# Second MLP of a two-layer decoder trunk: who rebuilds u's quadrants, where the norm's shift is added, and the order of loads and small operations around them

## Chip, cores and metric

One NeuronCore of a Trainium2 chip runs the whole program in one launch. The metric is the time of one execution on the device, in microseconds (us); lower is better.

## What is computed

The reference is a decoder trunk of two layers over 1024 tokens of width 1024, in float32. Cut to what matters here, layer 1 ends so (`h` is the residual stream, `ALPHA` is the DeepNorm factor):

```python
h = layer_norm(ALPHA * h + (1 + g_m) * y, ln_g[2], ln_b[2])      # norm 2: gain ln_g[2], shift ln_b[2]
u = modulate(h, sh_f, sc_f)                                      # h * (1 + sc_f) + sh_f
y = square(relu(u @ mlp_w_up[1])) @ mlp_w_down[1]                # 1024 -> 4096 -> 1024: the second MLP
h = layer_norm(ALPHA * h + (1 + g_f) * y, ln_g[3], ln_b[3])      # norm 3: the output
```

## The kernel before

**Precision.** Each float32 operand of a matmul is kept as two parts: `high`, a rounded copy (made by ScalarE), and `low`, the raw value less the high part (made by VectorE, or for a few weights by GpSimd). One product is three matmuls: high by high, high by low, low by high (lines 2627 to 2629).

**Engines.** TensorE is PE in the profile, VectorE is DVE, ScalarE is ACT, GpSimd is POOL, SyncE is SP. Every engine has one written-out order of instructions; semaphores (`wait_ge`, `then_inc`) join them. SyncE issues most transfers, in its own order.

**The second MLP** works in eight chunks of 512 hidden units.

- *Chunk 0* is plain (`mlp_chunk`). Eight up groups (24 matmuls each, hidden block f by half of the tokens, in the order `UP` = (0,0), (1,0), (0,1), (1,1), (2,0), (3,0), (2,1), (3,1)), then sixteen down groups (12 matmuls each, token tile t by half of the features). TensorE's third up group is the first that needs u of all eight token tiles (`ut_ready`, counted by `make_lo`, line 1876); the fifth needs the low part of weight block 118, and the down groups need six weight blocks (`low`, line 1592) and the low parts of the hidden values. PSUM banks for the groups form a ring of three, so TensorE can be two groups ahead of VectorE's additions to `resid` (line 2004).
- *Chunks 1 to 6* run in a hardware loop (`both_chunk`) and do both products by a scheme of seven half-size products on quadrants instead of eight: P7, P4, P2, P1, P6, P5, P3 for the up product (two groups of 12 matmuls each), then the same for the down product (four groups of 6 matmuls each). A chunk has 336 matmuls. Four of the seven up products need sums of u's quadrants, which are made once, during chunk 0's down groups. The low parts of u's quadrants lie in DRAM (`ulo_dram`) and are loaded again for each product into a ring of three places (`ring_load`, `ring_in`).
- *Chunk 7*, the last, does the up product on quadrants and the down product plainly (16 groups of 12 matmuls), with norm 3 beside it.

**Norm 2's affine.** `resid` holds the normalised rows. They are multiplied by ALPHA x gain (`lnrows[:, 0, :]`) and ALPHA x shift (`lnrows[:, 1, :]`) is added: for token tiles 0 to 3 by VectorE (`affine_turned`, lines 1964 and 1965, during chunk 0's up groups), for tiles 4 to 7 by GpSimd (lines 902 and 903).

**u's quadrants.** `u_whole` and `ulo` are the same memory: making the low part overwrites the raw u. So the raw quadrants are first rebuilt as high plus low, by GpSimd (line 908, one instruction of 128x2048 for each quadrant, the first two from up group 6 on, the others from up group 8 on). Then, one or two beside each down group d (`beside_first`), VectorE makes four sums (`u_sum`), ScalarE their high parts (line 1504), VectorE their low parts (`u_sum_low`, line 2553), ScalarE writes the high part in place (line 1509), and SyncE stores the low part to `ulo_dram`. The temporary places are `w_whole` 0, 1 and 6, 7 and `stage`. The rows `a21` and `a22` of chunk 1's up weights load into `w_whole` 6 and 7, which are free only after that; `a11` and `a12` load into `acc` and `scratch`. The up weights' own sums are `first_up_sum` (line 2373) to `fourth_up_sum` (line 2389), and `both_up_low` (line 2395) makes the low part of each product's weights.

**In chunks 1 to 7** a product's result of the last three slots (P6, P5, P3) shares a PSUM bank with the one before it, so TensorE waits for VectorE's `up_add` (line 2425), which takes the bank's content to `h_blocks`. Around P3 VectorE's order is: `up_add(4, ...)` twice, low part of P3's weights, low part of H11, `up_add(5, 0)`, low part of H12, `up_add(5, 1)`.

Of the kernel before, what the change touches and what calls it, by code (L numbers as in the profile page):

```python
# [312 lines left out]
def build(nc, stream, early, xt, x, consts, out):  # L313
# [8 lines left out]
    with ctx:  # L322
# [189 lines left out]
        sum_lo_stored = [sem(f"sum_lo_stored{n}") for n in range(4)]  # L512
# [124 lines left out]
        def spare(n):  # L637

            if n == 0:
                return stage[:].rearrange("p a (k n) -> p (a k) n", k=2)  # L640
            return w_whole[:, 6 * (n - 1):6 * (n - 1) + 2, :].rearrange("p a (k n) -> p (a k) n", k=2)

        SUM_PLACES = (("P7", (0, 1), None), ("P6", (1, 1), 2), ("P4", (1, 0), 1), ("P5", (0, 0), 0))
# [23 lines left out]
        def _(sp):  # L667
# [43 lines left out]
            up_row("a11", 0, 0)  # L711
            up_row("a12", 0, 0)
            for n, (product, where, tmp) in enumerate(SUM_PLACES):
                sp.wait_ge(u_sum_lo, n + 1)
                src = fr(quarter(ulo, *where)) if tmp is None else spare(tmp)
                sp.dma_start(ulo_dram[UPS.index(product)], src).then_inc(sum_lo_stored[n], 16)
# [11 lines left out]
            ring_load("P2")  # L728
            with sp.Fori(0, len(SEVEN)) as i:
# [50 lines left out]
        def _(pool):  # L780
# [137 lines left out]
            pool.wait_ge(group_done, both_start(FIRST["mlp1"], CHUNKS - 1) + 14)  # L918
            load_rows(3)

            def add_row(t):

                pool.wait_ge(scaled_out, t + 1)
                pool.tensor_tensor(resid[:, t, 0:D], resid[:, t, 0:D], lnrows[:, 1, :],
                                   ALU.add).then_inc(final_by_pool, 1)
# [8 lines left out]
        def _(act):  # L934
# [457 lines left out]
            def both_up(first, q, i, last=False):  # L1392
# [57 lines left out]
                both_up_hi(first, "P1", q, i, 4)  # L1450
                copy(2, 0, H11)
                copy(2, 1, H11)
                both_up_hi(first, "P6", q, i, 6)
                if last:
                    act.wait_ge(loads_used, N_STAGE + 4 * q + 4)
                    last_high(LAST_D_HI, B12, 6)
                    last_high(LAST_D_HI, B22, 6)
                squared(3, 0, H11)
                squared(3, 1, H11)
                both_up_hi(first, "P5", q, i, 8)  # L1460
                if last:
                    last_high(LAST_D_HI, B11, 8)
                    last_high(LAST_D_HI, B21, 8)
                squared(4, 0, H12)
                squared(4, 1, H12)
                both_up_hi(first, "P3", q, i, 10)
                if last:
                    last_high(LAST_H_HI, H11, 10)
# [66 lines left out]
        def _(v):  # L1535
# [1019 lines left out]
            def beside_first(d):  # L2555
# [9 lines left out]
                if 6 <= d <= 9:  # L2565
                    u_sum_low(d - 6)
# [745 lines left out]
```

## Time and profile before

| what | value |
|---|---|
| median of 3 runs | 2184.2 us (2183.64 to 2184.84) |
| the profiled execution: its time | 2181.93 us |
| the profiled execution: its span, first to last instruction | 2180.2 us |
| TensorE busy | 2105.5 us, 97% of the span |
| VectorE busy | 1508.2 us, 69% |
| ScalarE busy | 882.3 us, 40% |
| GpSimd busy | 297.5 us, 14% |
| mean granted TensorE clock | 0.993 |

The profile is of one execution. Busy time is the sum of an engine's instructions; a busy TensorE is not one at its peak, since matmuls overlap: one lasts 0.39 us and the next starts 0.23 us after it. The second MLP takes the stretch from 1496.8 us to the end.

### The profile page before, as it was taken

What the parts mean: (1) busy time and instruction counts of PE and PEld (TensorE: products, weight loads), DVE (VectorE), ACT (ScalarE), POOL (GpSimd) and SP (SyncE); (2) the same over time, 40 slices, a digit from 0 to 9 for tenths busy, and PEclk for the clock granted to TensorE, in tenths of its full rate; (3) what the DMA queues carried; (4) which work ended last, traced back from release to release, by engine and by line L of the source; (5) the groups of instructions that cost most, each with busy time, mean ns of one, the idle gap of its engine ahead of it and who ended that gap; (6) DMA issues with size and microseconds to landing.
All of it is one profiled execution on the core that took longest, in us unless ns stands there. A gap on an engine that the chain in (4) does not pass through costs nothing.

```text
span 2180.2 us, 28637 instructions
## 1 busy us (share of the span) xinstructions
PE 2105.5 (97%) x9816; PEld 1700.6 (78%) x9816; DVE 1508.2 (69%) x2332; ACT 882.3 (40%) x1525; POOL 297.5 (14%) x255
## 2 busy tenths in 40 slices
PE   6999999999999999999999999997799999999998
PEld 5888888878888888888887766676678888888876
DVE  7424666678677677677678566767878788778766
ACT  4201455162224234224247466545235434533542
POOL 0000220010011010010110022325301011011004
PEclk9999999999999999999999999998899999999999
DMA  7444643314323423323122101210364433533532
GB/s 293 138 105 126 123 119 112 111 31 134 118 77 105 123 69 115 110 78 121 58 97 92 47 20 39 69 49 20 116 230 156 172 117 135 202 125 110 189 106 97
DMA packets 77265, 242.67 MB, mean 111 GB/s; under 512 B 8368, under 2 KB 8544, under 8 KB 73216
## 3 DMA queue, kind: packets, MB, share of 16 engines
q1 hardware_dynamic: 67888, 217.08, 30.1%
q0 software_dynamic: 4944, 16.96, 3.7%
q10 hardware_dynamic: 4352, 7.56, 0.9%
q8 instruction: 50, 0.82, 0.2%
q14 instruction: 31, 0.25, 0.0%
HBM read 225.81 MB, written 15.76 MB: 111 GB/s over the span
## 4 chain that ended last, share of the span: by engine, by line
PE 82%; DVE 8%; ACT 3%; DMA 3%; issue 2%; SPq 1%; POOL 1%; ACTq 0%; DVEq 0%; POOLq 0%
PE ps L2627 25%; PE ps L2629 24%; PE ps L2628 24%; DMA stage<-in_stream 2%; PE ps L3092 1%; PE ps L3122 1%; PE ps L3106 1%; DVE ulo L1876 1%; DVE wlo L1592 1%; PE ps L2730 1%; DMA resid<-in_xt 1%; ACT whi L956 1%; DVE stage L1587 1%; PE ps L2871 1%; PE ps L2856 1%
## 5 line engine op out<-in xcount | busy, mean ns | idle before, releaser
L2629 PE MATMUL ps<-uhi,wlo 128*128 128x512 f32 x760 | 296.8, 391 | 0.0
L2627 PE MATMUL ps<-uhi,whi 128*128 128x512 f32 x704 | 277.2, 394 | 14.5 <-DVE ulo L1876 10.6
L2627 PE MATMUL ps<-whi,uhi 128*128 128x512 f32 x704 | 287.2, 408 | 2.6 <-ACT resid L1303 2.2
L2629 PE MATMUL ps<-whi,ulo 128*128 128x512 f32 x704 | 275.2, 391 | 0.0
L2628 PE MATMUL ps<-ulo,whi 128*128 128x512 f32 x704 | 275.2, 391 | 0.0
L2628 PE MATMUL ps<-wlo,uhi 128*128 128x512 f32 x704 | 274.6, 390 | 0.0
L2627 PEld LDWEIGHTS ps<-uhi,whi 128*128 128x128 f32 x704 | 132.8, 189 | 46.6 <-DVE ulo L1876 11.5
L2629 PEld LDWEIGHTS ps<-uhi,wlo 128*128 128x128 f32 x760 | 143.4, 189 | 30.2
L2627 PEld LDWEIGHTS ps<-whi,uhi 128*128 128x128 f32 x704 | 132.2, 188 | 38.6 <-issue 9.7
L2629 PEld LDWEIGHTS ps<-whi,ulo 128*128 128x128 f32 x704 | 132.1, 188 | 28.8
L2628 PEld LDWEIGHTS ps<-ulo,whi 128*128 128x128 f32 x704 | 132.9, 189 | 27.2
L2628 PEld LDWEIGHTS ps<-wlo,uhi 128*128 128x128 f32 x704 | 132.5, 188 | 25.0
L2091 DVE TENSOR_TENSOR resid<-ps,resid 128x512 f32<-128x512 f32 x168 | 112.6, 688 | 50.3 <-PE ps L2629 50.3
L956 ACT ACTIVATE whi<-stage 128x1024 fp32r<-128x1024 f32 x76 | 79.3, 1053 | 154.5 <-DMA stage<-in_stream 54.8
L1592 DVE TENSOR_TENSOR wlo<-stage,whi 128x1024 fp32r<-128x1024 f32 x76 | 92.9, 1231 | 64.9 <-ACT whi L956 64.5
L1554 DVE SCALAR_TENSOR_TENSOR acc<-stage,cs,acc 128x1024 f32<-128x1024 f32 x84 | 107.7, 1282 | 43.2 <-DMA stage<-in_stream 42.1
L2627 PE MATMUL ps<-whi,hhi 128*128 128x512 f32 x288 | 114.2, 397 | 13.5 <-DVE wlo L1592 11.9
L2455 DVE TENSOR_TENSOR resid<-ps,resid 128x512 f32<-128x512 f32 x168 | 109.1, 684 | 10.7 <-PE ps L2629 10.7
L1213 ACT ACTIVATE h_blocks<-ps 128x512 f32<-128x512 f32 x48 | 28.6, 596 | 209.9 <-PE ps L2629 209.8
L2628 PE MATMUL ps<-wlo,hhi 128*128 128x512 f32 x288 | 112.9, 392 | 0.0
L855 POOL TENSOR_TENSOR whi<-w_whole,wlo 128x1024 fp32r<-128x1024 f32 x12 | 28.9, 2410 | 496.3 <-DVE hhi L2055 486.2
L2629 PE MATMUL ps<-whi,hlo 128*128 128x512 f32 x240 | 94.2, 392 | 0.0
(430 smaller groups left out, 4643.7 us busy)
## 6 DMA issues: line engine op xcount, KB each, us to landing
stage<-in_stream SPq DMA_DIRECT2D x248, 512.0 KB, 3.6
hlo<-ulo_dram SPq DMA_DIRECT2D x28, 1024.0 KB, 4.8
ulo<-ulo_dram SPq DMA_DIRECT2D x21, 1024.0 KB, 5.3
w_whole<-in_stream SPq DMA_DIRECT2D x14, 512.0 KB, 5.5
aux<-in_early SPq DMA_DIRECT2D x8, 512.0 KB, 7.5
early_place<-in_early SPq DMA_DIRECT2D x8, 512.0 KB, 13.8
resid<-in_xt SPq DMA_DIRECT2D x8, 512.0 KB, 15.5
resid<-in_x POOLq DMA_DIRECT2D x8, 512.0 KB, 10.0
```

The costliest lines, as they stand in the source:

```text
L855: pool.tensor_tensor(w_part(lo), w_block(lo), fr(w_part(hi)), ALU.subtract).then_inc(w_low_by_pool, 1)
L956: act.activation(whi[:, slot_of(w), :], stage[:, n % 2, :], ACT.Copy).then_inc(hi_ready, 1)
L1213: act.activation(block, ps[:, g % RING, :], ACT.Relu).then_inc(act_evac, 1)
L1554: ins = v.scalar_tensor_tensor(acc[:], stage[:, n % 2, :], cs[:, 0, k:k + 1], acc[:], ALU.mult, ALU.add)
L1587: v.tensor_tensor(src, src, gate, ALU.mult).then_inc(scaled, 1)
L1592: v.tensor_tensor(wlo[:, slot_of(w), :], stage[:, n % 2, :], fr(whi[:, slot_of(w), :]), ALU.subtract).then_inc(loads_used, 1)
L1876: v.tensor_tensor(ulo[:, 4 * j:4 * j + 4, cut], u_whole[:, 4 * j:4 * j + 4, cut], fr(uhi[:, 4 * j:4 * j + 4, cut]), ALU.subtract).then_inc ...
L2091: v.tensor_tensor(dst, ps[:, bank, :], dst, ALU.add).then_inc(dve_evac, 1)
L2455: v.tensor_tensor(dst, ps[:, down_bank(first, product, t), :], dst, ALU.add).then_inc(dve_evac, 1)
L2627: pe.matmul(dst, left_hi, right_hi, start=start, stop=False, skip_group_check=more)
L2628: pe.matmul(dst, left_hi, right_lo, start=False, stop=False, skip_group_check=more)
L2629: return pe.matmul(dst, left_lo, right_hi, start=False, stop=stop, skip_group_check=more)
```

## The change

1. `SUM_PLACES`, `sum_parts`: the sums are taken in the order P7, P4, P6, P5. The temporaries of P4 and P5 are two places of the weights' operands (`place_r(AS2)`, `place_r(AS4)`) in two halves, P6's is `stage`. P7's low part is used where it lies; its store to DRAM counts on `ring_in[0]`, and `ring_load("P7")` before chunk 1 is gone.
2. SyncE: all four up rows are loaded as soon as chunk 0's up groups are done; the down rows `b12`, `b22` wait for P6's store.
3. The raw quadrants are rebuilt by VectorE (`raw_part`), beside down groups 0, 1, 3 and 6; the sums move to groups 2, 4, 5, 7, the low parts to 8, 9, 10 and 12, the weights' sums to 11, 14 and 15. Before the one at 14 VectorE waits for P5's low part to be stored.
4. Norm 2's gain is multiplied by VectorE for all eight tiles, one beside each up group of chunk 0 (`scaled_turned`). The shift is added in the last chunk: its row is loaded and scaled again there, GpSimd adds it to tiles 0 to 3 after up group 2, VectorE to tiles 4 to 7 beside down groups 0, 2, 4, 6. Norm 3's rows go to `h_blocks` 4 and 5, after up group 10 instead of 14.
5. Order: in chunks 1 to 6 VectorE does `up_add(5, 0)` ahead of P3's low part and `up_add(5, 1)` ahead of H12's. In the last chunk the low and high parts of the down weights are moved behind the `up_add`s.

```diff
-        SUM_PLACES = (("P7", (0, 1), None), ("P6", (1, 1), 2), ("P4", (1, 0), 1), ("P5", (0, 0), 0))
+        SUM_PLACES = (("P7", (0, 1)), ("P4", (1, 0)), ("P6", (1, 1)), ("P5", (0, 0)))
+
+        def sum_parts(n):
+
+            product, where = SUM_PLACES[n]
+            raw, own = quarter(u_whole, *where), quarter(ulo, *where)
+            if product == "P7":
+                return [(raw, quarter(uhi, *where), own)]
+            temps = [stage[:, h, :].bitcast(F32R).rearrange("p (f n) -> p f n", f=2) if product == "P6" else
+                     place_r((AS2, AS4)[h]) for h in range(2)]
+            return [(raw[:, 2 * h:2 * h + 2, :], temps[h], temps[h]) for h in range(2)]
...
             sp.wait_ge(group_done, FIRST["mlp1"] + 8)
-            up_row("a11", 0, 0)
-            up_row("a12", 0, 0)
-            for n, (product, where, tmp) in enumerate(SUM_PLACES):
+            for name in CHUNK_ROWS[4:]:
+                up_row(name, 0, 0)
+
+            def store_sum(n):
+
                 sp.wait_ge(u_sum_lo, n + 1)
...
-            sp.wait_ge(sum_lo_stored[1], 16)
-            up_row("a21", 0, 0)
-            up_row("a22", 0, 0)
-            sp.wait_ge(sum_lo_stored[3], 16)
+            for n in range(3):
+                store_sum(n)
+            sp.wait_ge(sum_lo_stored[1], 32)
             down_row("b12", 0, 0)
             down_row("b22", 0, 0)
-            sp.wait_ge(sum_lo_stored[0], 16)
-            ring_load("P7")
+            store_sum(3)
             after(first, 0, 0)
-            sp.wait_ge(sum_lo_stored[2], 16)
+            sp.wait_ge(sum_lo_stored[0], 32)
             ring_load("P4")
             ring_load("P2")
...
-            pool.wait_ge(rows_ready, 3)
-            for t in range(T // 2, T):
-                pool.wait_ge(tr_done, 2 * (TR_LN2 + t) + 2)
-                step.mark(pool.tensor_tensor(resid[:, t, 0:D], resid[:, t, 0:D], lnrows[:, 0, :], ALU.mult))
-                pool.tensor_tensor(resid[:, t, 0:D], resid[:, t, 0:D], lnrows[:, 1, :], ALU.add).then_inc(h_by_pool, 1)
-            pool.wait_ge(lo_stored, 48)
-            for n, (k, t) in enumerate(((0, 0), (1, 0), (0, 1), (1, 1))):
-
-                pool.wait_ge(group_done, FIRST["mlp1"] + (6 if n < 2 else 8))
-                pool.tensor_tensor(quarter(u_whole, k, t), fr(quarter(uhi, k, t)), fr(quarter(ulo, k, t)),
-                                   ALU.add).then_inc(raw_again, 1)
...
+            first = both_start(FIRST["mlp1"], CHUNKS - 1)
+            pool.wait_ge(group_done, first + 2)
+            pool.dma_start(lnrows[:, 1, :], consts["ln_b"][2].partition_broadcast(P)).then_inc(rows_in, 16)
+            pool.wait_ge(rows_ready, 4)
+            pool.wait_ge(dve_evac, DVE_BEFORE[first])
+            for t in range(T // 2):
+                pool.tensor_tensor(resid[:, t, 0:D], resid[:, t, 0:D], lnrows[:, 1, :], ALU.add).then_inc(h_by_pool, 1)
+            pool.wait_ge(group_done, first + 10)
...
+                if last:
+                    act.wait_ge(rows_in, 112)
+                    act.activation(lnrows[:, 1, :], lnrows[:, 1, :], ACT.Copy, scale=ALPHA).then_inc(rows_ready, 1)
...
+            sum_high(0)
+            sum_high(1)
+            sum_high(2)
+            high_in_place(1)
+            high_in_place(2)
+            sum_high(3)
             both_up_hi(first, "P7", 0, 0, -16)
+            high_in_place(3)
...
-                    low(B12, B12, LAST_D_HI[B12], 1, w_low)
-                    low(B22, B22, LAST_D_HI[B22], 2, w_low)
-                    up_add(3, 0, H11)
+                    up_add(3, 0, H11)
+                    low(B12, B12, LAST_D_HI[B12], 1, w_low)
                     up_add(3, 1, H11)
                     both_up_low("P5", q, i)
-                    low(B11, B11, LAST_D_HI[B11], 3, w_low)
                     up_add(4, 0, H12)
-                    low(B21, B21, LAST_D_HI[B21], 4, w_low)
+                    low(B22, B22, LAST_D_HI[B22], 2, w_low)
                     up_add(4, 1, H12)
                     both_up_low("P3", q, i)
-                    low(H11, H11, LAST_H_HI[H11], 5, h_low)
                     up_add(5, 0, H22)
+                    low(B11, B11, LAST_D_HI[B11], 3, w_low)
...
+                up_add(5, 0, H22)
                 both_up_low("P3", q, i)
                 inner_low("P1", H11)
-                up_add(5, 0, H22)
+                up_add(5, 1, H22)
                 inner_low("P2", H12)
-                up_add(5, 1, H22)
...
+            def raw_part(where):
+
+                v.wait_ge(lo_stored, 48)
+                v.tensor_tensor(quarter(u_whole, *where), fr(quarter(uhi, *where)), fr(quarter(ulo, *where)),
+                                ALU.add).then_inc(raw_again, 1)
...
             def beside_first(d):
 
+                if d == 0:
+                    raw_part((0, 1))
                 if d == 1:
-                    u_sum((0, 0), (0, 1), (0, 0), 3)
+                    raw_part((0, 0))
+                if d == 2:
+                    u_sum((0, 0), (0, 1), (0, 0), 2)
...
+            def scaled_turned(t):
+
+                v.wait_ge(tr_done, 2 * (TR_LN2 + t) + 2)
+                v.wait_ge(rows_ready, 3)
+                v.tensor_tensor(resid[:, t, 0:D], resid[:, t, 0:D], lnrows[:, 0, :], ALU.mult).then_inc(h_written, 1)
...
                 dst = resid[:, t, nh * HALF:(nh + 1) * HALF]
                 v.tensor_tensor(dst, ps[:, g % RING, :], dst, ALU.add).then_inc(dve_evac, 1)
+                if nh == 0 and t < T // 2:
+                    whole = resid[:, T // 2 + t, 0:D]
+                    v.wait_ge(rows_ready, 4)
+                    v.tensor_tensor(whole, whole, lnrows[:, 1, :], ALU.add).then_inc(h_written, 1)
```

## Rows read from the trace of the kernel before

**Rows 1.** The page's part 1, busy time of each engine.
```profile
PE 2105.5 (97%) x9816; PEld 1700.6 (78%) x9816; DVE 1508.2 (69%) x2332; ACT 882.3 (40%) x1525; POOL 297.5 (14%) x255
```

**Rows 2.** TensorE's waits from 1480 us on: total, times, longest.
```profile
PE ps L2627 <- DVE h_blocks L2425: 6.6, 9, 1.3
```

**Rows 3.** TensorE's timeline, chunk 0: start, duration, [idle before <- releaser].
```profile
1520.74 0.79 PE L2627 MATMUL ps<-uhi,whi 128*128 128x512 f32 x1 [9.91 <-DVE ulo L1876]
...
1526.87 0.39 PE L2629 MATMUL ps<-uhi,wlo 128*128 128x512 f32 x1
...
1535.73 0.50 PE L2627 MATMUL ps<-uhi,whi 128*128 128x512 f32 x1 [0.94 <-DVE wlo L1592]
...
1570.15 0.79 PE L2627 MATMUL ps<-whi,hhi 128*128 128x512 f32 x1 [11.94 <-DVE wlo L1592]
...
1603.00 0.39 PE L2627 MATMUL ps<-whi,hhi 128*128 128x512 f32 x1
...
1612.97 0.39 PE L2629 MATMUL ps<-whi,hlo 128*128 128x512 f32 x1
1614.73 0.50 PE L2627 MATMUL ps<-whi,hhi 128*128 128x512 f32 x1 [1.37 <-DVE resid L2004]
...
1619.61 0.49 PE L2627 MATMUL ps<-uhi,ninth 128*128 128x512 f32 x1 [1.82 <-DVE wlo L2395]
```

**Rows 4.** GpSimd's timeline, same stretch.
```profile
1501.44 2.38 POOL L902 TENSOR_TENSOR resid<-resid,lnrows 128x1024 f32<-128x1024 f32 x1
...
1547.49 10.57 POOL L908 TENSOR_TENSOR u_whole<-uhi,ulo 128x2048 f32<-128x2048 f32 x2 [24.59 <-PE ps L2629]
```

**Rows 5.** VectorE's timeline, same stretch.
```profile
1504.84 4.82 DVE L1876 TENSOR_TENSOR ulo<-u_whole,uhi 128x512 fp32r<-128x512 f32 x2 [3.41 <-ACT uhi L1125]
...
1548.09 5.51 DVE L1965 TENSOR_TENSOR resid<-resid,lnrows 128x1024 f32<-128x1024 f32 x1
```

**Rows 6.** VectorE's timeline, the same two operations in the first MLP's chunk 0.
```profile
479.64 1.30 DVE L1876 TENSOR_TENSOR ulo<-u_whole,uhi 128x512 fp32r<-128x512 f32 x2
...
504.46 1.23 DVE L1965 TENSOR_TENSOR resid<-resid,lnrows 128x1024 f32<-128x1024 f32 x1
```

**Rows 7.** TensorE's timeline, first MLP's chunk 0, third and fifth up group.
```profile
481.00 0.50 PE L2627 MATMUL ps<-uhi,whi 128*128 128x512 f32 x1 [0.70 <-DVE ulo L1876]
492.66 0.50 PE L2627 MATMUL ps<-uhi,whi 128*128 128x512 f32 x1 [0.48 <-DVE wlo L1592]
```

**Rows 8.** VectorE's timeline, chunk 0's down groups, two additions in a row.
```profile
1586.34 0.69 DVE L2004 TENSOR_TENSOR resid<-ps,resid 128x512 f32<-128x512 f32 x1
...
1589.14 0.69 DVE L2004 TENSOR_TENSOR resid<-ps,resid 128x512 f32<-128x512 f32 x1
```

**Rows 9.** Transfers, 1500 to 1630 us: size, median us from issue to landing.
```profile
ulo_dram<-w_whole SPq DMA_DIRECT2D x2, 1024.0 KB, 3.9
ulo<-ulo_dram SPq DMA_DIRECT2D x2, 1024.0 KB, 7.3
```

**Rows 10.** VectorE's, then TensorE's timeline in chunk 2 around P3.
```profile
1727.93 1.22 DVE L2395 TENSOR_TENSOR ninth<-lnrows,wlo 128x1024 fp32r<-128x1024 f32 x1 [2.31 <-ACT wlo L1390]
...
1730.20 0.68 DVE L2425 TENSOR_TENSOR h_blocks<-ps,h_blocks 128x512 f32<-128x512 f32 x1
...
1730.94 0.50 PE L2627 MATMUL ps<-uhi,wlo 128*128 128x512 f32 x1 [0.69 <-DVE h_blocks L2425]
```

**Rows 11.** GpSimd's, then VectorE's timeline in chunk 2's down groups.
```profile
1755.05 2.41 POOL L916 TENSOR_TENSOR wlo<-w_whole,whi 128x1024 fp32r<-128x1024 f32 x1 [65.03 <-DVE hhi L2436]
...
1756.62 1.92 DVE L2373 TENSOR_TENSOR w_whole<-w_whole 128x1024 f32<-128x1024 f32 x1
```

**Rows 12.** Last chunk: TensorE's waits in total, VectorE's P6 low part, TensorE's P6.
```profile
PE ps L2627 <- DVE h_blocks L2425: 2.5, 3, 1.3
...
2104.01 1.23 DVE L2395 TENSOR_TENSOR whi<-w_whole,wlo 128x1024 fp32r<-128x1024 f32 x1 [3.58 <-ACT wlo L1390]
...
2108.26 0.47 PE L2627 MATMUL ps<-ulo,wlo 128*128 128x512 f32 x1 [0.42 <-DVE h_blocks L2425]
```

More of the change, by code:

```diff
@@ L511, in build @@
         u_sum_lo = sem("u_sum_lo")
-        sum_lo_stored = [sem(f"sum_lo_stored{n}") for n in range(4)]
+        sum_lo_stored = [sem(f"sum_lo_stored{n}") for n in range(1, 4)]
         u_hi_whole = sem("u_hi_whole")
@@ L710, in _ @@
             sp.wait_ge(group_done, FIRST["mlp1"] + 8)
-            up_row("a11", 0, 0)
-            up_row("a12", 0, 0)
-            for n, (product, where, tmp) in enumerate(SUM_PLACES):
+            for name in CHUNK_ROWS[4:]:
+                up_row(name, 0, 0)
+            def store_sum(n):
                 sp.wait_ge(u_sum_lo, n + 1)
-                src = fr(quarter(ulo, *where)) if tmp is None else spare(tmp)
-                sp.dma_start(ulo_dram[UPS.index(product)], src).then_inc(sum_lo_stored[n], 16)
-            sp.wait_ge(sum_lo_stored[1], 16)
-            up_row("a21", 0, 0)
-            up_row("a22", 0, 0)
-            sp.wait_ge(sum_lo_stored[3], 16)
+                dst, parts = ulo_dram[UPS.index(SUM_PLACES[n][0])], sum_parts(n)
+                for h, (_, _, low) in enumerate(parts):
+                    size = 4 // len(parts)
+                    landed = sum_lo_stored[n - 1] if n else ring_in[0]
+                    sp.dma_start(dst[:, h * size:(h + 1) * size, :], fr(low)).then_inc(landed, 16)
+            for n in range(3):
+                store_sum(n)
+            sp.wait_ge(sum_lo_stored[1], 32)
             down_row("b12", 0, 0)
             down_row("b22", 0, 0)
-            sp.wait_ge(sum_lo_stored[0], 16)
-            ring_load("P7")
+            store_sum(3)
             after(first, 0, 0)
-            sp.wait_ge(sum_lo_stored[2], 16)
+            sp.wait_ge(sum_lo_stored[0], 32)
             ring_load("P4")
             ring_load("P2")
+            sp.wait_ge(sum_lo_stored[2], 32)
             with sp.Fori(0, len(SEVEN)) as i:
@@ L917, in _ @@
                                        ALU.subtract).then_inc(w_low_by_pool, 1)
-            pool.wait_ge(group_done, both_start(FIRST["mlp1"], CHUNKS - 1) + 14)
-            load_rows(3)
+            first = both_start(FIRST["mlp1"], CHUNKS - 1)
[6 more added lines that the diff above has]
+            pool.wait_ge(group_done, first + 10)
+            for r, src in enumerate(("ln_g", "ln_b")):
+                pool.dma_start(h_blocks[:, 4 + r, :], consts[src][3].partition_broadcast(P)).then_inc(rows_in, 16)
             def add_row(t):
                 pool.wait_ge(scaled_out, t + 1)
-                pool.tensor_tensor(resid[:, t, 0:D], resid[:, t, 0:D], lnrows[:, 1, :],
+                pool.wait_ge(rows_in, 144)
+                pool.tensor_tensor(resid[:, t, 0:D], resid[:, t, 0:D], h_blocks[:, 5, :],
                                    ALU.add).then_inc(final_by_pool, 1)
@@ L1986, in mlp_chunk @@
                         low(load0 + u, w)
-                    if residual and u in (2, 4, 6, 7):
+                    if beside:
+                        residual(u)
+                    elif residual and u in (2, 4, 6, 7):
                         residual((2, 4, 6, 7).index(u))
@@ L1995, in mlp_chunk @@
                         residual(3 + d // 3)
-                    if beside and t >= T // 2:
-                        v.wait_ge(h_by_pool, t + 1 - T // 2)
-                    else:
-                        v.wait_ge(h_written, before + (t + 1 if residual else T))
+                    v.wait_ge(h_written, before + (t + 1 if residual else T))
                     v.wait_ge(group_done, g + 1)
```

83 lines of the change are left out of this document (45 added, 38 removed).

## Prediction

> **What bounds the kernel now.** I read the page's busy times first. TensorE is busy for 97% of the span [rows 1], so the kernel is as long as TensorE's matmuls plus its stalls, and work on another engine counts only where TensorE waits for it. Next I read TensorE's waits from the second MLP on, then its timeline at each of them. The reader is to see that chunk 0 holds the large ones: 9.91 us before the third up group, 0.94 before the fifth, 11.94 before the first down group, 1.37 before the last down group and 1.82 before chunk 1's P7 [rows 3]. Nine small ones, 6.6 us together, all wait for an `up_add` [rows 2].
>
> A check on the whole stretch: 44 matmuls start between 1603.00 and 1612.97 [rows 3], one each 0.2267 us. From the third up group (1520.74) to chunk 1's P7 (1619.61) lie 98.87 us, and 6 x 24 + 16 x 12 = 336 matmuls, 76.2 us of work. So 22.7 us are lost there, on top of the 9.91 ahead of it. The idle times listed make 16.1 of them. Most of the rest is clock: after the long stall 14 matmuls take 6.13 us (1520.74 to 1526.87) in place of 3.17, a pitch of 0.44 us against 0.23, TensorE's lower level (1.2 GHz) against its upper (2.4 GHz), and the same comes again after 1570.15. After 0.94 to 1.82 us of idleness there is no such stretch.
>
> Why does VectorE come late? Its own timeline beside GpSimd's answers. While GpSimd adds and multiplies from 1501.44 and from 1547.49 on [rows 4], VectorE's operations with both inputs in SBUF last far longer: a pair of low parts 4.82 us, one add of 128x1024 5.51 us [rows 5]. The first MLP's chunk 0 has the same operations with no GpSimd arithmetic beside them: 1.30 and 1.23 us [rows 6]. There TensorE waits 0.70 us before the third up group, 0.48 before the fifth, and no long one comes before the down groups [rows 7]. So GpSimd's arithmetic makes both long stalls, and the first MLP shows the stretch without it.
>
> **The change, part by part.**
>
> *GpSimd's arithmetic leaves chunk 0* (eight row operations, four of 128x2048). The third up group then waits 0.70 instead of 9.91: 9.2 us gained, start at 1511.5. The clock stays at its upper level.
>
> *The gain on VectorE, one multiplication beside each up group.* In the first MLP the fifth up group starts 11.66 us after the third [rows 7], and no affine operation is ahead of the low part that it waits for. Now two multiplications are, up groups 0 and 1, at about 1.2 us each (an operation of that size, rows 6): 2.4 us straight onto the path. The fifth group starts at 1511.5 + 11.66 + 2.4 = 1525.6, with a stall of 2.9 us (0.48 + 2.4). The later multiplications (six) lie ahead of low parts for which four up groups of 5.44 us leave room, so I cost them at nothing; without that cover they would be 1.2 us each. The first down group follows without a stall at 1525.6 + 96 x 0.2267 + 0.1 = 1547.5. Against the old course the 22.7 lost shrink so far to 3.1 (2.9 and a restart of 0.2).
>
> *Rebuilding the quadrants and the sums on VectorE.* One addition to `resid` and one piece of 128x2048 take 2.80 us (1586.34 to 1589.14, rows 8), a down group 12 x 0.2267 = 2.72. Eleven such pairs (groups 0 to 10) let VectorE fall behind by 0.9 us; it starts about 1 us late, behind up group 7's multiplication. The ring of banks allows two groups, 5.4 us. So TensorE doesn't wait, and the down groups end at 1547.5 + 192 x 0.2267 = 1591.0. ScalarE, with P4, P6 and P5 in turn, gives P5's high part at about 1586, so VectorE's P5 low part ends near 1588.4; P7's weights' low part ends near 1590.1, ahead of 1591.0. All four up rows were loaded since 1547: the 1.37 and 1.82 are gone, P7 starts at 1591.0. Old 1619.7 less 1591.0 is 28.7: gained up to here, equal to 9.2 + 22.7 - 3.1 within 0.1.
>
> *What is late next.* Behind down group 14's addition VectorE waits for P5's store. Queued behind that wait are a weights' sum, the last addition, another sum, and P4's low part, for which TensorE waits. On SyncE the store stands behind the wait for P6's store and the rows `b12` and `b22`. Issued at 1588.5 to 1589.2, it lands after 3.9 to 7.3 us, the bounds of the nearest rows [rows 9]; I take 5, since most of the transfers around it in the old course are gone. 1594.2, and 1.14 + 0.6 + 1.14 + 1.2 behind it: P4's low part at 1598.3. TensorE wants it at 1591.0 + 5.44 = 1596.4. Cost 1.9 with the restart 2.0; bounds 1.0 and 4.5. `ring_load` of P4, issued at 1591, arrives at the same time or earlier.
>
> *`up_add(5, 0)` earlier, chunks 1 to 6.* P3's first group waits 0.69 for the `up_add` at 1730.20, which stood behind P3's low part (1727.93) and H11's [rows 10]. P5's first group ended 2.7 us before its second, at 1727.5, so the `up_add` runs at 1727.6 and P3's low part ends at 1729.4, ahead of 1730.2. Each stall costs its idle time and about 0.25 for the restart (a first matmul of 0.50 us and a later second one, rows 10). 6 x 0.94 = 5.6 us gained. Below: nothing, if another operation takes its place; above: 6.
>
> *The last chunk.* Three stalls of 2.5 us together [rows 12] and their restarts, 3.2 us. With `up_add`s ahead of the down weights' low parts all three go, if VectorE is undisturbed. But GpSimd now does four adds of 2.41 us (size of rows 11). Shift row issued at up group 2 (2091.6), landed and scaled by 2099.5: adds from 2099.6 to about 2110.5. The row in the trace that is nearest is a VectorE operation that started during one such GpSimd operation and took 1.92 in place of 1.22 us, ending 1.0 after it [rows 11]; additions with an input in PSUM keep 0.68. So each of four VectorE operations (P6's low part from 2104.01, B12's, P5's) ends about 1 us behind a GpSimd one: P6's at 2106.2, its `up_add` at 2106.8, due at 2107.7 (0.42 and a pitch before 2108.26, rows 12); P5's near 2111.5, due at 2113.1. Margins of 0.9 to 1.6 us, so no stall: 3.2 gained. Bound: four operations held 2.4 each on the path, 9.6 lost. The tail's four shift adds of 1.2 us fit in VectorE's idle 1.35 us for each pair of groups, or the ring of three, and are over before the end.
>
> The Trainium skill, page "SBUF — State Buffer", section "Who interferes with whom", says that a VectorE instruction with two SBUF inputs contends with a GpSimd instruction that reads SBUF, the loser blocked until the other is done. The trace agrees [rows 4 to 6]. The rule speaks against the four moved adds: where it decides the last chunk, the second rival's 2157 holds, and where the margins cover it, the forecast's sum.
>
> **Sum.** 28.7 - 2.0 + 5.6 + 3.2 = 35.5 us. The profiled execution took 2181.93 (span 2180.2): 2146.4. The median of the runs is 2.3 higher, 2184.2: 2148.7, and I give 2148.5.
>
> **Rivals.**
>
> 1. *Forecast: VectorE keeps pace* (0.65). 2144 (P4 and the fifth up group wait less) to 2152.
>
> 2. *GpSimd's adds hold VectorE in the last chunk* (0.10). For it: rows 5, where every operation was held. Against: pieces there were of 128x2048 or came without a pause, and the margins. The 3.2 aren't gained, and up to 5 us are lost: 2184.2 - 35.5 + 3.2 + 5 = 2157.
>
> 3. *The end of chunk 0 turns into VectorE's bound* (0.13): 16 additions at 0.6, 11 pieces at 2.2 [rows 8] and 7 operations of 128x1024 at 1.14 (1727.93 to 1730.20 is two, rows 10) are 41.8 us of work beside 43.5 of matmuls, then comes the wait for the store. If the store takes 7.3 and an earlier addition is late too, P7 and P4 wait 6 in all, perhaps with a stretch at 1.2 GHz (3 us, rows 3): 2148.5 + 7 = 2156. The stall of 2.9 in the up groups could also bring the lower clock; no row has one between 1.82 and 9.91 here: 3 more.
>
> 4. *The reorder moves the wait to P3's low part* (0.08): 5.6 not gained, 2154.
>
> 5. *Slower: VectorE's slowness isn't GpSimd's* (0.04), but of this place in memory or time. Then the long stalls stay and a rebuilt quadrant costs VectorE what it cost GpSimd, 10.57 / 2 = 5.3 us [rows 4]: 4 x (5.3 - 2.3) = 12 more beside down groups that have 1.7 to spare, and 3.9 of late start, 14; less 5.6 and 3.2: 2189. It decides from about 4.0 us for a rebuilt quadrant on, since 4 x (4.0 - 2.3) + 2.2 is what the other parts gain. Against it: rows 6.
>
> **Chances and range.** All but rival 5 are faster by over 0.2% (4.4 us; about what a measurement of this kernel tells from no change): 0.96; same 0.01; slower 0.03, both from rival 5. The range takes in the forecast and rivals 2 to 4 up to 2157; below, P4 without a wait and 2 us less at the fifth up group: 2184.2 - 39.5 = 2144.
>
> **What would show it.** In the new profile: no VectorE operation over 2.4 us in chunk 0; TensorE idle 0.7 us before the third up group, about 2.9 before the fifth, none before the down groups, 1 to 4 before P4 of chunk 1, none at P3 in chunks 1 to 7; clock in chunk 0 at 2.4 GHz throughout; VectorE operations of 2 to 3 us beside GpSimd's four adds. A new TensorE stall in the last chunk, or one over 3 us ahead of chunk 1, makes the prediction wrong.

## The result, and the profile after

| | median us | runs |
|---|---|---|
| before | 2183.92 | 2181.99 to 2184.84, 4 runs |
| after | 2158.37 | 2156.27 to 2160.41, 4 runs |

The ratio is 0.9884, 95% interval 0.9867 to 0.9901: 25.5 us faster, not the 35.7 of the forecast, and 1.4 us beyond the upper end of the range. The profiled execution took 2157.85 us, its span is 2155.9. The page's busy times, which answer to [rows 1]:

```profile
PE 2101.1 (97%) x9816; PEld 1702.4 (79%) x9816; DVE 1502.8 (70%) x2343; ACT 883.2 (41%) x1529; POOL 270.2 (13%) x248
```

The shares hardly moved; what moved are the waits. TensorE's from 1480 us on, the view of [rows 2], all but one of 0.6 for issue:

```profile
PE ps L2676 <- DVE wlo L2417: 6.2, 1, 6.2
PE ps L2676 <- DVE spare_r L2417: 4.0, 1, 4.0
PE ps L2676 <- DVE wlo L1615: 2.8, 1, 2.8
PE ps L2779 <- ACT u_whole L1125: 0.9, 1, 0.9
PE ps L2676 <- DVE ulo L1899: 0.7, 1, 0.7
```

The nine waits for an `up_add`, the two long ones and those of 1.37 and 1.82 are gone. The 0.7 and the 2.8 were forecast. Two are not as forecast: 6.2 us before P4 of chunk 1 (1.9 in the sum) and 4.0 us before P1 of the last chunk (nothing in the sum). TensorE's timeline, beside [rows 3] and [rows 12]:

```profile
1513.99 0.50 PE L2676 MATMUL ps<-uhi,whi 128*128 128x512 f32 x1 [0.69 <-DVE ulo L1899]
...
1527.99 0.50 PE L2676 MATMUL ps<-uhi,whi 128*128 128x512 f32 x1 [2.82 <-DVE wlo L1615]
...
1593.69 0.39 PE L2676 MATMUL ps<-uhi,ninth 128*128 128x512 f32 x1
...
1605.49 0.79 PE L2676 MATMUL ps<-ulo,hhi 128*128 128x512 f32 x1 [6.21 <-DVE wlo L2417]
...
1608.58 0.39 PE L2677 MATMUL ps<-hlo,hhi 128*128 128x512 f32 x1
...
2079.60 0.80 PE L2676 MATMUL ps<-uhi,hhi 128*128 128x512 f32 x1 [4.00 <-DVE spare_r L2417]
...
2083.09 0.40 PE L2678 MATMUL ps<-uhi,spare_r 128*128 128x512 f32 x1
```

This execution came to the second MLP 2.47 us later than the one of before: the last transposes ahead of the up groups start at 1506.75, and at 1504.28 before. The program up to the transposes is the same in both, but for GpSimd's row operations from 1501 us on; the executions of the changed kernel and its variants have from 1504.7 to 1507.6 there. Some 0.7 us of it is one stall of 2.25 us near 1361 us, after which TensorE ran at its lower level here and not in the execution of before. With the 2.47 taken off, P7 of chunk 1 starts at 1591.2, where the forecast has 1591.0. Chunk 0 went as worked out.

**Before P4.** VectorE's timeline:

```profile
1591.90 1.22 DVE L2417 TENSOR_TENSOR wlo<-w_whole,ninth 128x1024 fp32r<-128x1024 f32 x1
1593.04 0.68 DVE L2026 TENSOR_TENSOR resid<-ps,resid 128x512 f32<-128x512 f32 x1
1601.07 1.23 DVE L2405 TENSOR_TENSOR w_whole<-w_whole,acc 128x1024 f32<-128x1024 f32 x1 [7.34 <-DMA ulo_dram<-ninth]
...
1603.94 1.22 DVE L2417 TENSOR_TENSOR wlo<-w_whole,hhi 128x1024 fp32r<-128x1024 f32 x1
```

SyncE's issues:

```profile
1590.93 0.90 SPq L691 DMA_DIRECT2D stage<-in_stream  x2
1591.87 0.47 SPq L725 DMA_DIRECT2D ulo_dram<-whi  x1
1592.38 0.43 SPq L725 DMA_DIRECT2D ulo_dram<-ninth  x1
1593.88 1.00 SPq L707 DMA_DIRECT2D hlo<-ulo_dram  x2
```

The transfers issued from 1590 to 1598 us (size, median us from issue to landing), beside [rows 9]:

```profile
hlo<-ulo_dram SPq DMA_DIRECT2D x2, 1024.0 KB, 10.6
stage<-in_stream SPq DMA_DIRECT2D x2, 512.0 KB, 5.5
ulo_dram<-whi SPq DMA_DIRECT2D x1, 512.0 KB, 7.8
ulo_dram<-ninth SPq DMA_DIRECT2D x1, 512.0 KB, 8.7
```

P5's store leaves right behind the rows `b12` and `b22` (1 MB), and 2 MB of ring loads follow. Its second half takes 8.7 us, more than the upper bound of 7.3; it also leaves 0.7 us later than forecast (1592.38 less 2.47, against 1589.2), as the rows' issue takes 0.90 us ahead of it. VectorE stands for 7.34 us at the wait for it, with P4's low part queued behind. After 6.21 us of idleness TensorE's next seven matmuls take 3.09 us (1605.49 to 1608.58) and not 1.59: the lower clock, 1.5 us more.

**Before P1 of the last chunk.** GpSimd's timeline:

```profile
2065.01 0.65 POOL L917 DMA_DIRECT2D lnrows<-in_ln_b  x1 [13.10 <-PE ps L2678]
2072.77 12.34 POOL L921 TENSOR_TENSOR resid<-resid,lnrows 128x1024 f32<-128x1024 f32 x4 [7.11 <-ACT lnrows L1459]
```

VectorE's timeline beside it:

```profile
2074.04 2.21 DVE L2430 TENSOR_TENSOR w_whole<-stage,gate_row 128x1024 f32<-128x1024 f32 x1 [5.35 <-DMA stage<-in_stream]
2076.17 3.37 DVE L2417 TENSOR_TENSOR spare_r<-acc,hhi 128x1024 fp32r<-128x1024 f32 x1
2079.47 3.39 DVE L2417 TENSOR_TENSOR whi<-w_whole,wlo 128x1024 fp32r<-128x1024 f32 x1
```

GpSimd began as soon as the shift's row was there and scaled, which is beside P1's low part and not only P6's. The forecast put the four additions at 2099.6 to 2110.5 in old time, they ran from 2072.77 to 2085.11 here, some 2099.6 to 2111.9 with the shift of 26.8 us between the two executions. So their place was right. What I overlooked is that VectorE's gate of row `b21` and P1's low part, which were over at 2100.4 before, are pushed into them, because `b21` is late: idle for 5.35 us at that wait, and the gate starts at 2074.04 where before it would be 2071.3 (2098.07 less 26.8). Then operations of 1.22 us take 2.21, 3.37 and 3.39. The row `b21` is issued at 2065.31, 0.3 us after the shift's row. The transfers issued from 2064 to 2068 us:

```profile
lnrows<-in_ln_b POOLq DMA_DIRECT2D x1, 512.0 KB, 6.4
stage<-in_stream SPq DMA_DIRECT2D x1, 512.0 KB, 8.7
```

**The tail and the loop** went as forecast or better. Of VectorE's four shift additions two take 1.22 us and two 3.17, beside an addition of norm 3 on GpSimd, and TensorE waits for none. A chunk of the loop lasts 76.25 us where it lasted 77.69 (from one first matmul of the down product to the next): 1.44 us, six times 8.6, against 5.6 in the sum.

### The profile page after: what moved, and what is told of

Read it like the earlier page. It is cut to its first block, busy times and chain, and to the rows that moved or that the text cites. A ratio compares the mean times of both kernels' runs of the same rounds, so it can differ in the third digit from the quotient of the medians.

```text
span 2155.9 us, 28666 instructions
## 1 busy us (share of the span) xinstructions
PE 2101.1 (97%) x9816; PEld 1702.4 (79%) x9816; DVE 1502.8 (70%) x2343; ACT 883.2 (41%) x1529; POOL 270.2 (13%) x248
## 4 chain that ended last, share of the span: by engine, by line
PE 86%; DVE 5%; DMA 3%; ACT 3%; issue 1%; SPq 1%; POOL 0%; DVEq 0%; ACTq 0%; POOLq 0%
PE ps L2676 26%; PE ps L2678 26%; PE ps L2677 26%; DMA stage<-in_stream 2%; PE ps L3141 1%; PE ps L3171 1%; PE ps L3155 1%; DMA resid<-in_xt 1%; PE ps L2779 1%; ACT whi L962 1%; PE ps L2905 1%; DVE wlo L1615 1%; PE ps L2920 1%; PE ps L2909 1%; DVE ulo L1899 1%
```

## The experiments

Each kernel ran beside the one before on the same chip; a time is the median of two to five executions, and the ratio is to the kernel before there. "The changed kernel" stands for 2158.37 us unless another number is given; measured again (below) it took 2156.52, so a difference to it is known to about 2 us.

**The reorder alone.** The kernel before with the order of chunks 1 to 6 changed:

```diff
+                up_add(5, 0, H22)
                 both_up_low("P3", q, i)
                 inner_low("P1", H11)
-                up_add(5, 0, H22)
+                up_add(5, 1, H22)
                 inner_low("P2", H12)
-                up_add(5, 1, H22)
```

> The kernel before with only the loop's reorder (up_add(5, 0) ahead of P3's low part, up_add(5, 1) ahead of H12's). The prediction gave this 5.6 us (six stalls of 0.69 and their restarts). The profile of the changed kernel shows a loop period of 76.25 us where it was 77.68, so the new theory is 6 x 1.43 = 8.6 us, to about 2175.5, with no TensorE stall at P3 in chunks 1 to 6. Rival: the longer gain comes from another part of the change (GpSimd or VectorE arriving earlier in the loop), then 4 to 6 us here and a period near 76.7.

2174.74 us, ratio 0.9957 (0.9940 to 0.9974), 9.6 us faster than the 2184.39 beside it. The waits for `up_add` fall from nine to three:

```profile
PE ps L2627 <- DVE h_blocks L2425: 2.5, 3, 1.3
```

This part is worth more than I costed, and all of it is the reorder's: a chunk of this kernel's loop lasts 76.29 us (from one first matmul of the down product to the next), the changed kernel's 76.25. In the trace of before the stall at P3 costs 1.0 us as forecast (0.69 idle and the restart), and smaller gaps further on in the chunk, where matmuls start 0.33 or 0.37 us after the last one and not 0.23 (between 1747 and 1765 us, 0.4 us together), go with it. Why they do was not tried by itself. That VectorE came late to the down product too would make them, but is not shown.

**P5's store ahead of the two rows.**

```diff
-            for n in range(3):
+            for n in range(4):
                 store_sum(n)
             sp.wait_ge(sum_lo_stored[1], 32)
             down_row("b12", 0, 0)
             down_row("b22", 0, 0)
-            store_sum(3)
```

> The changed kernel with P5's store issued ahead of the rows b12 and b22. Theory (the store waits among other transfers): 1 MB less stands ahead of it and it is issued 0.6 us earlier, so it lands about 5 us after its issue and not 9; TensorE's wait before chunk 1's P4 falls from 6.2 to 1 to 3 us and the stretch at the lower clock goes: 4 to 6 us faster than the changed kernel, about 2153. Rival (VectorE is simply loaded there, or the two ring loads issued 2 us later hold the store): wait of 5 to 6 us stays, 2158.

2155.5 us, ratio 0.9868 (0.9852 to 0.9885). The store's second half lands after 4.2 us in place of 8.7, and the wait before P4 goes to 2.9 us, but in the total of TensorE's waits another stands last in it:

```profile
PE ps L2675 <- DMA hlo<-ulo_dram: 2.9, 1, 2.9
```

So the rows ahead of the store made it late (with the 0.9 us that their issue takes), and behind that stood P4's own ring load, which the prediction had "at the same time or earlier". The expectation had the lower clock gone, and it is not: TensorE starts at its upper level and falls to the lower 1.1 us later, for 8 matmuls (TensorE's timeline):

```profile
1603.12 0.49 PE L2675 MATMUL ps<-ulo,hhi 128*128 128x512 f32 x1 [2.90 <-DMA hlo<-ulo_dram]
...
1604.22 0.63 PE L2676 MATMUL ps<-hlo,hhi 128*128 128x512 f32 x1
```

In this execution, the fifth up group's stall of 2.8 us did bring the lower clock, which it had not in the changed kernel (the matmuls left out start 0.43 us apart):

```profile
1526.43 0.79 PE L2675 MATMUL ps<-uhi,whi 128*128 128x512 f32 x1 [2.83 <-DVE wlo L1614]
...
1532.49 0.40 PE L2677 MATMUL ps<-uhi,wlo 128*128 128x512 f32 x1
```

**P4's load ahead of the rows as well.**

```diff
-            for n in range(3):
+            for n in range(4):
                 store_sum(n)
-            sp.wait_ge(sum_lo_stored[1], 32)
-            down_row("b12", 0, 0)
-            down_row("b22", 0, 0)
-            store_sum(3)
             after(first, 0, 0)
             sp.wait_ge(sum_lo_stored[0], 32)
             ring_load("P4")
+            sp.wait_ge(sum_lo_stored[1], 32)
+            down_row("b12", 0, 0)
+            down_row("b22", 0, 0)
             ring_load("P2")
```

> The changed kernel with SyncE's order at the end of chunk 0: P5's store, then P4's ring load, then b12 and b22, then P2's ring load. In e2_store_first the wait before P4 was 2.9 us for P4's own load, behind b12 and b22. Theory (bytes in the queue ahead of what is needed): both P4's load and P5's store now land before or near the time they are needed, wait of 0 to 1.5 us, about 6 to 8 us faster than the changed kernel, 2151. Rival: P2 or the rows become the next late ones: the same 3 us come back before P2, 2155.

2152.21 us, ratio 0.9851 (0.9835 to 0.9868). VectorE's wait for the store is 1.56 us, TensorE's before P4 0.43, with no lower clock after it; a new one of 0.82 comes at P6. VectorE's timeline at the store's wait:

```profile
1594.79 1.22 DVE L2404 TENSOR_TENSOR w_whole<-w_whole,acc 128x1024 f32<-128x1024 f32 x1 [1.56 <-DMA ulo_dram<-ninth]
```

Two of TensorE's waits in total:

```profile
PE ps L2675 <- DVE h_blocks L2446: 0.8, 1, 0.8
...
PE ps L2675 <- DVE wlo L2416: 0.4, 1, 0.4
```

This is 6.2 us under the changed kernel, and 4.3 under its second measurement. In the trace chunk 1's down product starts 5.8 us earlier (1660.59 against 1666.88, less the 0.5 by which this execution was ahead at the second MLP). So of the 7.9 us that P4 cost, nearly all go, and about 1 us comes back at P6.

**The last chunk without GpSimd's additions.** GpSimd's four additions of the shift are left out; the row is still loaded.

```diff
-            pool.wait_ge(dve_evac, DVE_BEFORE[first])
-            for t in range(T // 2):
-                pool.tensor_tensor(resid[:, t, 0:D], resid[:, t, 0:D], lnrows[:, 1, :], ALU.add).then_inc(h_by_pool, 1)
```

> The changed kernel without GpSimd's four adds in the last chunk (the shift isn't added to tiles 0 to 3); the row is still loaded. If both causes act (the row's load holds back b21 by 2.8 us, and the adds hold VectorE for 3.2 us more): stall before P1 of about 1.0 us, where it was 4.0, full clock, about 2153.5. If the held operations alone make the stall: none. If the transfer alone makes it: 4.0 us as before.

2152.38 us, ratio 0.9854 (0.9835 to 0.9874). The wait before P1 is 0.7 us. Row `b21` is as late as in the changed kernel, but nothing is stretched (VectorE's timeline):

```profile
2073.47 1.23 DVE L2427 TENSOR_TENSOR w_whole<-stage,gate_row 128x1024 f32<-128x1024 f32 x1 [5.19 <-DMA stage<-in_stream]
2074.62 1.22 DVE L2414 TENSOR_TENSOR spare_r<-acc,hhi 128x1024 fp32r<-128x1024 f32 x1
```

**The last chunk without the row's load.** The shift's row is left out; the additions stay, and take a row that is there already. ScalarE, in place of scaling the row, copies a token tile's row onto itself (not in the cut below).

```diff
-            pool.dma_start(lnrows[:, 1, :], consts["ln_b"][2].partition_broadcast(P)).then_inc(rows_in, 16)
...
-                pool.tensor_tensor(resid[:, t, 0:D], resid[:, t, 0:D], lnrows[:, 1, :], ALU.add).then_inc(h_by_pool, 1)
+                pool.tensor_tensor(resid[:, t, 0:D], resid[:, t, 0:D], gate_row[:, 0:D], ALU.add).then_inc(h_by_pool, 1)
```

> The changed kernel without the load of the shift row; the eight adds take another row (gate_row), so the arithmetic is changed there. If both causes act: b21 lands as before the change, VectorE's gate on it starts near 2071.3 in the changed kernel's times, P1's low part starts before or just with GpSimd's first add, stall of 0 to 1.5 us before P1, and P6's low part may be held. If the held operations alone make the stall: about 3 us stays. If the transfer alone: none, and VectorE's operations beside the adds keep 1.2 us.

2151.52 us, ratio 0.9850 (0.9831 to 0.9870). The wait before P1 is 0.8 us. Here `b21` is late by 0.5 us only, P1's low part is stretched as in the changed kernel, and the next three passes of that size take 2.45, 2.82 and 2.82 us (VectorE's timeline):

```profile
2069.80 1.23 DVE L2428 TENSOR_TENSOR w_whole<-stage,gate_row 128x1024 f32<-128x1024 f32 x1 [3.05 <-DMA stage<-in_stream]
2070.95 3.43 DVE L2415 TENSOR_TENSOR spare_r<-acc,hhi 128x1024 fp32r<-128x1024 f32 x1
```

The two runs together: each cause alone leaves 0.7 to 0.8 us of the 4.0. It takes the late row `b21` and the held passes to make the stall. The landing of `b21` went from 8.7 us (issued at 2065.31, 0.3 us after the shift row's 512 KB) to 6.4.

**GpSimd multiplies the gain into tiles 4 to 7 again.** VectorE does tiles 0 to 3 only.

```diff
+            pool.wait_ge(rows_ready, 3)
+            for t in range(T // 2, T):
+                pool.wait_ge(tr_done, 2 * (TR_LN2 + t) + 2)
+                pool.tensor_tensor(resid[:, t, 0:D], resid[:, t, 0:D], lnrows[:, 0, :], ALU.mult).then_inc(h_by_pool, 1)
...
                     if beside:
-                        residual(u)
+                        if u < T // 2:
+                            residual(u)
```

> The changed kernel with one part undone by half: GpSimd multiplies the gain into tiles 4 to 7 again (four operations of 128x1024 from 1501 us on, where the kernel before had eight), VectorE into tiles 0 to 3 alone. If GpSimd's reading is what holds VectorE: the low parts of tiles 5 and 6 are held until about 1512, the third up group waits 4 to 5 us (0.7 in the changed kernel, 9.9 before), and the clock may fall. If the slowness belongs to the place in memory or the time: 0.7 us stays.

2161.05 us, ratio 0.9894 (0.9874 to 0.9914). Half of GpSimd's old arithmetic in that place brings back half of the stall, 4.8 us before the third up group, by VectorE's held passes. GpSimd's timeline:

```profile
1503.64 10.33 POOL L911 TENSOR_TENSOR resid<-resid,lnrows 128x1024 f32<-128x1024 f32 x4
```

VectorE's beside it:

```profile
1507.04 4.68 DVE L1905 TENSOR_TENSOR ulo<-u_whole,uhi 128x512 fp32r<-128x512 f32 x2 [3.42 <-ACT uhi L1135]
...
1512.93 2.19 DVE L1905 TENSOR_TENSOR ulo<-u_whole,uhi 128x512 fp32r<-128x512 f32 x2
```

It is only 2.7 us slower than the changed kernel (4.5 than its second measurement), since a later start shortens the waits further on: 4.1 us more of idleness and 2.3 of lower clock behind it, less 2.3 at the fifth group (2.8 to 0.5) and 1.0 at P4 (6.2 to 5.2), make 3.1.

**GpSimd's arithmetic out of the kernel before.** All else is as before. GpSimd's additions and multiplications touch one column, and the quadrants that it rebuilt are filled with a constant.

```diff
-                step.mark(pool.tensor_tensor(resid[:, t, 0:D], resid[:, t, 0:D], lnrows[:, 0, :], ALU.mult))
+                step.mark(pool.tensor_tensor(resid[:, t, 0:1], resid[:, t, 0:1], lnrows[:, 0, 0:1], ALU.mult))
...
-                pool.tensor_tensor(quarter(u_whole, k, t), fr(quarter(uhi, k, t)), fr(quarter(ulo, k, t)),
-                                   ALU.add).then_inc(raw_again, 1)
+                pool.memset(quarter(u_whole, k, t), 0.5).then_inc(raw_again, 1)
```

> The kernel before, with GpSimd's eight row operations of chunk 0 cut to one column and its four rebuilt quadrants replaced by a fill with a constant of the same size (writes only, reads nothing): that arithmetic is left out. If GpSimd's arithmetic makes both long stalls and only its reads hold VectorE: 0.7 and about 0 us in place of 9.9 and 11.9, and with the two stretches at the lower clock 25 us faster than before, about 2159. If its writes hold VectorE too: the second stall stays in part, about 2168 to 2172. If GpSimd isn't the cause: no change.

2157.89 us, ratio 0.9886 (0.9869 to 0.9902). Both long stalls go with nothing else changed: 0.7 us before the third up group, 1.6 before the fifth, none before the down groups. That is the cause of chunk 0's loss, shown by itself. It is also as much as the whole change gave: what the reorder and the last chunk's order added there was lost again before P4 and P1. The fills still write 128x2048 each, and VectorE isn't held beside them. GpSimd's timeline:

```profile
1536.53 3.57 POOL L908 MEMSET u_whole<- 128x2048 f32 x2 [29.96 <-PE ps L2628]
```

VectorE's beside it:

```profile
1537.10 1.23 DVE L1964 TENSOR_TENSOR resid<-resid,lnrows 128x1024 f32<-128x1024 f32 x1
...
1538.85 1.22 DVE L1586 TENSOR_TENSOR stage<-stage,gate_row 128x1024 f32<-128x1024 f32 x1
```

The Trainium skill, page "SBUF — State Buffer", section "Who interferes with whom", names a GpSimd instruction that reads SBUF as the one that a VectorE instruction with two SBUF inputs contends with; one that only writes is not in it. These rows agree (1.23 and 1.22 us beside the fills, 5.51 beside the additions of [rows 5]).

**The gain's multiplications later.**

```diff
-                        residual(u)
+                        for t in {2: (0,), 3: (1,), 4: (2,), 5: (3,), 6: (4, 5, 6), 7: (7,)}.get(u, ()):
+                            residual(t)
```

> The changed kernel with VectorE's eight gain multiplications in other up groups (none beside groups 0 and 1, one each beside 2 to 5, three beside 6, one beside 7). The fifth up group should wait 0.5 us in place of 2.8, as in the first MLP: 2.3 us faster than the changed kernel, about 2156, if nothing later takes it back. Rival: VectorE comes later to the down groups and the end of chunk 0 gives it back, no change.

2157.72 us, ratio 0.9880 (0.9864 to 0.9897). The fifth up group's wait goes from 2.8 to 1.7 us only, not to 0.5 as expected. The kernel before without GpSimd's arithmetic has no multiplication there either, and waits 1.6. What is left is ScalarE's: VectorE's low part of the block waits for ScalarE's high part of it, and ahead of that ScalarE has issued three stores, which it doesn't in the first MLP at that place:

```profile
1517.84 2.76 ACTq L1385 DMA_DIRECT2D ulo_dram<-ulo  x3
1523.62 1.22 DVE L1615 TENSOR_TENSOR wlo<-stage,whi 128x1024 fp32r<-128x1024 f32 x1 [0.26 <-ACT whi L962]
```

That the stores alone make the difference to the first MLP was not tried. In the time, the difference to the changed kernel can't be told from nothing.

**The last chunk's shift by VectorE alone.** GpSimd adds nothing there. VectorE makes its four additions, one behind `B22`'s low part and three behind `H22`'s, and the shift row's load waits for up group 4 in place of 2. ScalarE scales the row behind P6's high parts instead of ahead of them (not in the cut below). The expectation calls that "earlier"; it is later by two groups, behind `b21`, and its second rival is to be read so.

```diff
-            pool.wait_ge(group_done, first + 2)
+            pool.wait_ge(group_done, first + 4)
             pool.dma_start(lnrows[:, 1, :], consts["ln_b"][2].partition_broadcast(P)).then_inc(rows_in, 16)
...
                     low(B22, B22, LAST_D_HI[B22], 2, w_low)
+                    shift_added(0)
...
+                    for t in range(1, T // 2):
+                        shift_added(t)
```

> The changed kernel with one thing other in the last chunk: the four additions of the shift that GpSimd makes are made by VectorE too (eight additions of about 1.22 us, none stretched), placed around the low parts of the down product, and the shift row is loaded earlier (beside the up group with number 4), so that its 512 KB do not travel with row b21. Theory (the 4.0 us before product P1 are the late row b21 and then VectorE's passes held beside GpSimd's additions): the wait of 4.00 before P1 goes to under 0.5 and the lower clock after it goes too, together 4.0 + 1.4 = 5.4 us less, about 2153. Rival 1: VectorE, with four more additions of 1.22 (4.9 us), is itself late before one of the last chunk's down groups or before P1, 2 to 4 us, and the time stays at 2156 to 2158. Rival 2: the earlier row load delays another row, and a wait of 1 to 3 us appears at an up group of the last chunk. The wait of 6.2 before P4 stays under each.

2151.52 us, ratio 0.9852 (0.9837 to 0.9867), against 2156.52 for the changed kernel on the same chip: 5.0 less, with no wait of TensorE before P1 or elsewhere in the last chunk. VectorE is ahead there, and the three additions cost 3.49 us in a gap of its work (VectorE's timeline):

```profile
2073.61 1.23 DVE L2431 TENSOR_TENSOR w_whole<-stage,gate_row 128x1024 f32<-128x1024 f32 x1 [2.67 <-DMA stage<-in_stream]
2074.75 1.22 DVE L2413 TENSOR_TENSOR spare_r<-acc,hhi 128x1024 fp32r<-128x1024 f32 x1
...
2099.50 3.49 DVE L2420 TENSOR_TENSOR resid<-resid,lnrows 128x1024 f32<-128x1024 f32 x3
```

**The changed kernel again**, on that chip:

> The changed kernel as it is, beside the two others on the same chip. Both theories: 2158.4 within 2 us, waits of 6.2 before P4 and 4.0 before P1; it shows how far the differences of the others can be trusted.

2156.52 us (2155.69 to 2158.84), ratio 0.9877 (0.9862 to 0.9892), with waits of 6.1, 4.0 and 2.8 us.

**Three edits together**: the order at the head, the gain later, the shift by VectorE.

> Three edits of the changed kernel together: SyncE's order at the head (P5's store, P4's load, then b12, b22, P2's load; alone it gave 2152.2 against 2158.4), the gain's multiplications spread over later up groups (alone 2157.7), and the additions of the shift by VectorE with the earlier row load (e9). Theory: the stalls are independent and what each edit took away adds up: 6.2 for the head, 5.4 for P1, 0.7 to 1.1 for the fifth up group: 2158.4 - 6.2 - 5.4 - 0.9 = 2145.9, range 2144 to 2148. Rival: as the head runs 6 us earlier, something else of chunk 1 is late in its place (the head alone showed a new wait of 0.82 before P6): a wait of 2 us or more there, and 2148 to 2151.

2143.70 us (2142.07 to 2144.13), ratio 0.9814 (0.9801 to 0.9828): 40.0 us under the kernel before, 12.8 under the changed one beside it. What is left of TensorE's waits from 1480 us on, all but one of 0.6 for issue:

```profile
PE ps L2680 <- DVE wlo L1610: 1.6, 1, 1.6
PE ps L2783 <- ACT u_whole L1120: 0.9, 1, 0.9
PE ps L2680 <- ACT h_blocks L1398: 0.7, 1, 0.7
PE ps L2680 <- DVE ulo L1894: 0.7, 1, 0.7
```

The savings add up: alone the three gave about 6.2, 0.7 and 5.0 us, 11.9 together, against 12.8 here. The expectation had 2144 to 2148, just above it. That they add up fits stalls with causes of their own; no run takes the edits two by two. TensorE is at its upper level throughout the second MLP in this trace; and the rival's wait of 2 us or more in chunk 1 didn't come. The wait before P4 is 0.7, now for ScalarE's copy of a result.

## Why the prediction failed where it did

By its steps:

1. *Cause of chunk 0's loss*: right, and shown from both sides (GpSimd's arithmetic taken from the kernel before gives about 26 us; half of it put back brings 4.8 us of stall).
2. *Third and fifth up group*: 0.69 and 2.82 us, forecast 0.70 and 2.9. The first is right; the second came out by luck. It was 0.48 from the first MLP and 2.4 for two multiplications. Without the two it is 1.6 to 1.7 here (three runs), so they cost 1.2; the other 1.2 stands behind ScalarE, and the first MLP's row, the base of the forecast, doesn't have it. The later multiplications hid behind the up groups.
3. *Down groups and rebuilt quadrants*: the pair of addition and rebuilding took 2.80 us again, TensorE didn't wait, P7 started within 0.3 us of the forecast. Up to there 28.4 us gained, 28.7 forecast.
4. *What is late next* (P4): **the first step that failed, by the size of the store's term.** The place, the wait and what is queued behind it were named; the store was given 5 us with a bound of 7.3 and took 8.7, and I counted 2.0 for what cost 7.9 (6.21 idle, 1.5 of lower clock, 0.2 of restart). Of the 5.9 between them 3.7 is the store's landing, 0.7 its later issue and 1.5 the clock, which the forecast had at nothing. The sentence that failed is "I take 5, since most of the transfers around it in the old course are gone". The change had itself put the rows' 1 MB directly ahead and the ring loads' 2 MB right behind. The runs with the store, then P4's load, moved ahead show both.
5. *The reorder in the loop*: right, undersized: 8.6 from the trace and 9.6 in the run alone, 5.6 forecast. It priced the stall at P3 (1.0 us a chunk, as measured) and not the four small gaps behind it. The interval of that run reaches from 5.7 to 13.1 us.
6. *The last chunk*: **the second step that failed.** The three waits went (3.2 gained as forecast), TensorE waited for neither P6 nor P5 (in the run without the row's load neither, where P1 had come 0.8 us late and not 5.8), and yet 5.8 us went before P1 (4.00 idle, 1.7 of lower clock, 0.1 of restart). I laid the four additions over the work that was beside them in the old trace, and left out the DMA that the step issues: the row's 512 KB make `b21` late by 2.8 us (0.5 without them), and so VectorE's gate and P1's low part slide under the additions. The hold itself was priced low too: a pass was to end about 1 us behind GpSimd's, some 2.2 us in all, and took up to 3.43. Rival 2 had the mechanism and even the price of 5 us, at the wrong product and with 0.10.
7. *The tail*: right.

The sum: 28.4 - 7.9 + 8.6 + 3.3 - 5.8 = 26.6 us, less the 2.5 by which this execution came late to the second MLP, is 24.1; the spans differ by 24.3. Against the forecast's 35.5 that is 0.3 less in chunk 0, 5.9 less at P4, 5.8 less before P1, and 3.0 more in the loop. One slip of arithmetic in the prediction, 2184.2 - 39.5 = 2144 where it is 2144.7, changes nothing. The rivals that cost such stalls (2 and 3) were each priced alone, and the range ended where one of them came; here parts of both came together.

## What to carry to other kernels

A step that is moved brings its transfer with it: write down what is in the queue ahead of it and behind it in the new order, and take landing times from rows with the same bytes around them, not from rows with a quiet queue. When an engine is slowed by another, look not only at the work that was beside it in the old trace but at what a late input would push there. Margins under 1 us on one engine and a wait on a transfer that shares the queue are not independent: price them together. A wait read in another stage carries over only if every engine on its chain has the same work there: here 1.2 us behind ScalarE hid inside a number that came out right.

## What the runs showed of the hardware

- A half of P5's store (512 KB) took 2.6 to 2.7 us (first half) and 3.5 to 4.2 us (second half, behind the first) from issue to landing with no row ahead, in the two runs with the store first; behind 1 MB of rows and ahead of 2 MB it took 7.8 and 8.7. P4's and P2's loads of 1 MB took 10.6 behind all that, and 7.2 with P4's ahead of the rows (medians of the two).
- VectorE's operation of 128x1024 with both inputs in SBUF, beside GpSimd's of the same size one after another, took 2.45 to 3.43 us in place of 1.22 (2.21 where it began 1.3 us into GpSimd's), and GpSimd's took 3.09 in place of 2.41 (12.34 for four): both pay. In [rows 11] it was 1.92. GpSimd's fill of 128x2048 held nothing.
- The same stall of 2.8 us before the fifth up group left TensorE at its upper level (2.4 GHz) in six of seven executions and brought the lower (1.2 GHz) for 13 matmuls in the seventh: from 1526.43 to 1532.49 it started 14 matmuls in 6.06 us, which take 3.2 us at the upper level. After 5.9 to 6.2 us of idleness 7 to 14 matmuls ran at the lower level, after 4.0 us 7 to 13. It does not always follow at once: with the store first it came 1.0 to 1.1 us after the restart, both behind 2.90 us and behind 4.00 us. One profile doesn't show this spread.
